# A two-layer streaming encoder: softmax weights scaled on VectorE ahead of the product, copies of q and k moved behind the previous pair, and another order of steps in stick-breaking attention

## Chip, core and metric

The kernel runs on one core of one Trainium2 chip. The metric is the device time of one execution in microseconds (us). Engines are named as in the profile: PE is TensorE (matmuls and transposes), DVE is VectorE, ACT is ScalarE, POOL is GpSimd, SP is SyncE. Each engine runs its own instructions in order and waits on semaphores for the others.

## The reference, cut to what matters

One inference step of two layers over 1024 prompt rows and 64 sample rows of width 1024. Layer 0 has two groups of eight heads behind one projection: A, softmax attention over a chunk's band with a bias, and B, stick-breaking attention. Layer 1 has C (latent attention, causal by chunk) and D (grouped queries, a window, a learned sink per head). Each layer then has an output projection with a residual and a gated feed-forward block.

```python
def softmax_attend(q, k, v, bias, mask, scale, sink=None):        # A, C and D
    s = einsum('...qgrd,...kgd->...grqk', q, k) * scale + bias
    s = where(mask, s, NEG_INF)
    p = softmax(s, axis=-1)                     # with a sink: one more column, then dropped
    return einsum('...grqk,...kgd->...qgrd', p, v)
...
def stick_breaking(q, k, v, q_pos, k_pos):                        # B
    z = einsum('bqhd,bkhd->bhqk', q, k) * (q.shape[-1] ** -0.5)
    vis = k_pos[None, :] < q_pos[:, None]
    log_beta = where(vis, log_sigmoid(z), NEG_INF)
    log_keep = where(vis, log_sigmoid(-z), 0.0)
    later = cumsum(log_keep, axis=3, reverse=True) - log_keep
    return einsum('bhqk,bkhd->bqhd', exp(log_beta + later), v)
```

## The kernel before

**Stages.** In the profiled execution the norm and the first projections end at 104 us; then come A (105 to 430), B (430 to 779), layer 0's output projection and feed-forward block, layer 1's projections, C (1910 to 2199), D (2199 to 2364), and the rest of layer 1. Outside A to D nothing is changed but the place of the copies for the first pairs. Each of the four stages handles its eight heads as four pairs, one after the other; a pair has nine query tiles (eight of 128 rows, one of 64), so 18 units of one tile and one head.

**One pair.** Every pair begins with `open`, a barrier of PE, ACT, DVE and POOL. Behind it, in A, B and C, ACT copies `q_next` to `q` (`move_scalar`, L364; in C two copies, L361 and L362) and DVE copies `k_next` to `k` (`move_vector`, L375; in C four copies, L371 and L372), and PE's first scores wait for both (`wait_moved`). While a pair runs, PE also computes the projections of the next pair piece by piece (`products`, L295 and L287) into one PSUM bank; a result can begin only when the one before it has been copied out of the bank (`leave`, on ACT L332 or DVE L333). The pieces stand at fixed places in PE's order, between scores, transposes and products with v. POOL splits the next pair's weights into two parts, six pieces a pair in A (L315).

**Softmax units (A, C, D).** PE computes scores (L638); DVE adds the bias and takes the row's maximum (`ve_front`, L887 and L891; in C L895 and L897); ACT takes exp in place in `wk` and sums the rows into `rowsum` (`sc_weights`, L781); PE transposes `wk` block by block into the two banks `pst` (`pe_turn`, L660), which ACT and DVE copy out in turn (`read_turned`, L796); PE multiplies by v (`pe_out`, L681). The weights are not normalised before that product. Instead DVE inverts the two sums of a tile and writes two diagonal matrices (`ve_diagonal`, L931 and L936; in A their buffer is called `over`), PE multiplies these by ones, which spreads the inverse along the output's columns (L673), ACT copies that to SBUF (`sc_output`, L762) and DVE multiplies output by it (`ve_keep`, L946). The next tile's output waits for `kept`.

**B.** `Sticks` cuts a pair into 26 items of up to 512 keys, two heads in alternation; wide tiles take two items a head, the later keys first, with a sum carried over. An item runs: scores on PE (L1068, with the causal mask L1075), on ACT the part above a limit (`sc_above`, L1151, a step of its own), on DVE the cap at that limit (`ve_cap`, L1195), on ACT exp and ln (`sc_logs`, L1158 and L1160), on DVE a scan and a subtraction (`ve_sum`, L1210 and L1215, which ends the use of the item's score bank, semaphore `mid`), on ACT exp (`sc_exp`, L1167), on PE transposes (L1087). There are four score banks, and every second step PE computes the scores of two items:

```python
if s % 2 == 0 and s + 2 < self.per: self.pe_two_scores(e, j, s + 2)
...
if i >= 4: e.wait_ge(self.mid, j * self.per + i - 2)
```

So at an even step s PE waits until DVE has ended `ve_sum` of item s-1, and then computes the scores of items s+2 and s+3. At step s DVE runs `ve_sum` of item s and behind it `ve_cap` of item s+2. In the last pair PE computes pieces of the output projection (L1331) in place of the next pair's.

Of the kernel before, what the change touches and what calls it, by code (L numbers as in the profile page):

```python
# [226 lines left out]
class Stream:  # L227
# [129 lines left out]
    def move_scalar(self, e, p):  # L357
        m = self.m
        self.wait_left(e, p, len(self.results))
# [6 lines left out]
    def move_vector(self, e, p):  # L366
        m = self.m
        self.wait_left(e, p, len(self.results))
# [34 lines left out]
class Attend:  # L403
# [7 lines left out]
    def __init__(self, nc, mem, kind, otile, io, stream=None, first=0):  # L411
# [18 lines left out]
        self.inv, self.diagonal, self.spread = sem("inverse"), sem("inverse_diagonal"), sem("inverse_spread")  # L430
# [220 lines left out]
    def pe_turn(self, e, j, u):  # L651
        m, nq = self.m, self.nq(u)
        e.wait_ge(self.probs, j * UNITS + u + 1)
# [10 lines left out]
    def pe_out(self, e, j, t, more):  # L664
# [4 lines left out]
        if self.kind != "B":  # L669
            e.wait_ge(self.diagonal, j * NQT + t + 1)  # L670
            m.apart(e)
            for h in range(2):
                e.matmul(m.po[HEAD * h:HEAD * h + HEAD, P:P + nq], m.ones[0:nq, 0:HEAD], m.diag[0:nq, h, 0:nq],  # L673
                         start=True, stop=True, skip_group_check=True)
# [12 lines left out]
    def scalar(self, e, j, more):  # L687
        m, kind, st = self.m, self.kind, self.stream
        self.open(e, j)
        if st:  # L690
            st.move_scalar(e, j + self.p0)
        else:
            e.activation(m.q[:, :], m.o[:, bass.ds(j + self.otile, 1), :], ACT.Copy).then_inc(self.qcopied, 1)
        if more:
            st.wait_moved(e, j + self.p0)
        for step in range(-1, UNITS + 2):
            self.leave_next(e, "s", j, step, more)
            splits = Stream.BY_TILE if kind == "A" else Stream.SPLITS
            if more and not st.latent and step in splits:
                st.split_high(e, j + self.p0, splits[step])  # L700
            if kind == "B":
# [6 lines left out]
            else:  # L708
                self.sc_weights(e, j, step + 1)
# [43 lines left out]
    def sc_output(self, e, j, t):  # L753

        m = self.m
        nq, q0 = self.nq(2 * t), self.qcol(2 * t)
        e.wait_ge(self.out, j * NQT + t + 1)
        if self.kind == "B":
            m.apart(e)
            e.activation(m.o[:, bass.ds(j + self.otile, 1), q0:q0 + nq], m.po[:, 0:nq], ACT.Copy).then_inc(self.kept, 1)  # L760
        else:
            e.activation(m.spread[:, 0:nq], m.po[:, P:P + nq], ACT.Copy).then_inc(self.spread, 1)  # L762
# [68 lines left out]
    def vector(self, e, j, more):  # L831
        m, kind, st = self.m, self.kind, self.stream
        self.open(e, j)
        if st:
            if kind != "C":
                e.wait_ge(m.cache_in, (j + self.p0) * 32 + 32)
            st.move_vector(e, j + self.p0)
# [10 lines left out]
        for step in range(-1, UNITS + 2):  # L848
            self.leave_next(e, "v", j, step, more)
            if not more and self.tail and step <= UNITS:  # L850
# [6 lines left out]
            elif kind == "C":  # L857
                self.ve_front(e, j, step + 1)
            else:
# [5 lines left out]
            if kind != "B":  # L865
                if step % 2 and 0 < step < UNITS:
                    self.ve_diagonal(e, j, step // 2)
                if step >= 3 and step % 2:
                    self.ve_keep(e, j, (step - 3) // 2)
# [51 lines left out]
    def ve_diagonal(self, e, j, t):  # L921
# [1370 lines left out]
```

## Time and profile before

| | |
|---|---|
| time, median of 3 runs | 3289.34 us (3288.97 to 3292.38) |
| profiled execution: its time, its span | 3290.42 us, 3288.9 us |
| mean granted clock of PE | 0.97 of full speed |
| PE busy over the span | 3012.7 us, 92% |
| DVE, ACT, POOL busy | 54%, 30%, 20% |
| A, B, C, D together | 105 to 779 us and 1910 to 2364 us |

The span is the profiled execution's, and what lies outside it is 1.5 us. The 92% is a mean over stages with different limits, so the stages of the change have to be read one by one. A granted clock of 1.00 is 2.4 GHz, and 0.50 is 1.2 GHz.

### The profile page before, as it was taken

What the parts mean: (1) busy time and instruction counts of PE and PEld (TensorE: products, weight loads), DVE (VectorE), ACT (ScalarE), POOL (GpSimd) and SP (SyncE); (2) the same over time, 40 slices, a digit from 0 to 9 for tenths busy, and PEclk for the clock granted to TensorE, in tenths of its full rate; (3) what the DMA queues carried; (4) which work ended last, traced back from release to release, by engine and by line L of the source; (5) the groups of instructions that cost most, each with busy time, mean ns of one, the idle gap of its engine ahead of it and who ended that gap; (6) DMA issues with size and microseconds to landing.
All of it is one profiled execution on the core that took longest, in us unless ns stands there. A gap on an engine that the chain in (4) does not pass through costs nothing. (4 is left out here: it accounts for less than half of the span.)

```text
span 3288.9 us, 50368 instructions
## 1 busy us (share of the span) xinstructions
PE 3012.7 (92%) x17992; PEld 2628.5 (80%) x17992; DVE 1776.7 (54%) x3277; ACT 976.0 (30%) x2197; POOL 672.5 (20%) x376
## 2 busy tenths in 40 slices
PE   5888888889899999999989989988989999999996
PEld 4777777765699999999988845555569999999996
DVE  4333357775475555565565144455447555655565
ACT  3333367763321111111131033345332111111111
POOL 2111111100232223233231100000023223323330
PEclk8999999999999999999999999989999999999998
DMA  2111110100111111111111100000111111111111
GB/s 92 36 40 40 40 48 30 36 26 24 42 52 46 46 40 46 46 46 41 38 38 39 45 13 8 5 5 19 32 39 52 46 46 40 45 44 46 46 33 55
DMA packets 52794, 127.55 MB, mean 39 GB/s; under 512 B 11761, under 2 KB 19969, under 8 KB 52641
## 3 DMA queue, kind: packets, MB, share of 16 engines
q1 hardware_dynamic: 44160, 108.33, 10.4%
q0 software_dynamic: 5312, 16.80, 1.5%
q8 instruction: 120, 1.97, 0.3%
q10 hardware_dynamic: 3168, 0.18, 0.1%
q14 instruction: 34, 0.27, 0.0%
HBM read 111.52 MB, written 13.76 MB: 38 GB/s over the span
## 5 line engine op out<-in xcount | busy, mean ns | idle before, releaser
L1457 PE MATMUL ps<-hh,wh 128*128 128x384 f32 (+1 forms) x2112 | 698.2, 331 | 28.9 <-POOL wl L1578 17.9
L1457 PE MATMUL ps<-hl,wh 128*128 128x384 f32 (+1 forms) x2112 | 696.6, 330 | 0.0
L1457 PE MATMUL ps<-hh,wl 128*128 128x384 f32 (+1 forms) x2112 | 695.9, 330 | 0.0
L1578 POOL TENSOR_TENSOR wl<-raw,wh 128x1024 fp32r<-128x1024 f32 x132 | 382.4, 2897 | 1013.4 <-ACT wh L1512 1013.4
L1457 PEld LDWEIGHTS ps<-hh,wh 128*128 128x128 f32 x2112 | 400.5, 190 | 33.8 <-POOL wl L1578 18.9
L1457 PEld LDWEIGHTS ps<-hh,wl 128*128 128x128 f32 x2112 | 400.6, 190 | 0.0
L1457 PEld LDWEIGHTS ps<-hl,wh 128*128 128x128 f32 x2112 | 399.2, 189 | 0.4
L1512 ACT ACTIVATE wh<-raw 128x1024 fp32r<-128x1024 f32 x132 | 138.6, 1050 | 427.5 <-PE pot L1478 295.9
L295 PE MATMUL pot<-hh_mix,wh_mix 128*128 128x384 f32 (+1 forms) x576 | 209.7, 364 | 41.3 <-ACT q_next L332 15.4
L1522 ACT ACTIVATE tail<-u 128x2 f32<-128x2 f32 x88 | 17.9, 203 | 713.2 <-DVE u L1632 713.2
L1650 DVE SCALAR_TENSOR_TENSOR gates<-u,par,gates 128x1090 f32<-128x1090 f32 x88 | 203.9, 2317 | 3.1
L295 PE MATMUL pot<-hl_mix,wh_mix 128*128 128x384 f32 (+1 forms) x576 | 193.6, 336 | 0.0
L295 PE MATMUL pot<-hh_mix,wl_mix 128*128 128x384 f32 (+1 forms) x576 | 193.2, 335 | 0.0
L1665 DVE TENSOR_TENSOR x<-pst,x 128x384 f32<-128x384 f32 (+1 forms) x264 | 139.6, 535 | 92.6 <-PE pst L1478 90.8
L1478 PE MATMUL pst<-gh,wh 128*128 128x322 f32 (+1 forms) x528 | 175.6, 333 | 14.5 <-DVE x L1665 14.5
L1478 PE MATMUL pst<-gl,wh 128*128 128x322 f32 (+1 forms) x528 | 173.7, 329 | 0.0
L1478 PE MATMUL pst<-gh,wl 128*128 128x322 f32 (+1 forms) x528 | 173.3, 328 | 0.0
L1631 DVE TENSOR_TENSOR u<-ps,rms_ffn 128x256 f32<-128x256 f32 x88 | 37.4, 425 | 244.8 <-PE ps L1457 244.7
L315 POOL TENSOR_TENSOR wl_mix<-w,wh_mix 128x512 fp32r<-128x512 f32 x50 | 65.2, 1308 | 494.1 <-ACT wh_mix L309 494.1
L295 PEld LDWEIGHTS pot<-hh_mix,wh_mix 128*128 128x128 f32 x576 | 112.4, 195 | 65.3 <-issue 30.5
L1629 DVE TENSOR_TENSOR u<-ps,rms_ffn 128x384 f32<-128x384 f32 x176 | 96.8, 552 | 122.3 <-PE ps L1457 122.1
L796 ACT ACTIVATE pt<-pst 128x128 f32<-128x128 f32 (+4 forms) x216 | 87.1, 413 | 212.9 <-PE pst L660 148.8
(285 smaller groups left out, 6141.2 us busy)
## 6 DMA issues: line engine op xcount, KB each, us to landing
raw<-in_ffn_w SPq DMA_DIRECT2D x132, 512.0 KB, 3.3
w<-in_w SPq DMA_DIRECT2D x64, 256.0 KB, 2.6
raw_mix<-in_w SPq DMA_DIRECT2D x12, 512.0 KB, 3.5
w<-in_w_out SPq DMA_DIRECT2D x16, 256.0 KB, 2.7
strip<-in_bias POOLq DMA_DIRECT2D x5, 640.0 KB, 4.2
x<-in_x SPq DMA_DIRECT2D x4, 768.0 KB, 9.5
out_y<-x SPq DMA_DIRECT2D x2, 1536.0 KB, 6.3
out_bv<-vt POOLq DMA_DIRECT2D x4, 512.0 KB, 3.0
```

Of the source, the lines that this page charges most:

```text
L295: mm = e.matmul(m.pnext[:, 0:b - a], y[:, half % 3, at], x[:, k, a:b], start=start, stop=last and y is m.wl)
L315: e.tensor_tensor(m.wl[:, i % 3, :], m.w[:, i % 3, :], m.wh[:, i % 3, :].bitcast(F32), ALU.subtract).then_inc(self.low, 1)
L796: return e.activation(dst, src, ACT.Copy) if who == "s" else e.tensor_copy(dst, src)
L1457: mm = e.matmul(bank[:, 0:b - a], w[:, n % 3, k * P:(k + 1) * P], x[:, k, a:b], start=k == 0 and first, stop=k == KT - 1 and w is m.wl)
L1478: mm = e.matmul(bank[:, 0:b - a], w[:, n % 3, col:col + P], x[:, 2 * par + k, a:b], start=k == 0 and first, stop=k == 1 and w is m.wl)
L1512: e.activation(m.wh[:, s, :], m.raw[:, s, :], ACT.Copy).then_inc(self.high, 1)
L1522: e.activation(m.tail[:, g % 2, 2 * tile, :], row[:, SEQ:SEQ + 2], ACT.Copy)
L1578: e.tensor_tensor(m.wl[:, n % 3, :], m.raw[:, n % 3, :], m.wh[:, n % 3, :].bitcast(F32), ALU.subtract).then_inc(self.low, 1)
L1629: e.tensor_tensor(row[:, 2 + a:2 + b], bank[:, 0:b - a], rms[:, 0:b - a], ALU.mult).then_inc(self.left, 1)
L1631: e.tensor_tensor(row[:, 2 + a:2 + SEQ], bank[:, 0:SEQ - a], rms[:, 0:SEQ - a], ALU.mult)
L1650: e.scalar_tensor_tensor(out[:, :], row[:, 2:T + 2], w(2), out[:, :], ALU.mult, ALU.add).then_inc(self.conv, 1)
L1665: e.tensor_tensor(m.x[:, mt, a:b], bank[:, 0:b - a], m.x[:, mt, a:b], ALU.add).then_inc(self.banks_free, 1)
```

## The change

In A, C and D the spreading through diagonals goes: two PE matmuls a tile (four rows of the trace), DVE's two diagonals and its product, and ACT's copy of the spread inverse become a plain ACT copy of the output. In its place DVE inverts each unit's sum and scales the unit's weights in place (`ve_scale`, a tensor_scalar of the unit's whole width, up to 640 columns in A, 1024 in C, 256 in D), and `pe_turn` waits for `scaled` in place of `probs`. In A, DVE's scaling and the next front, and ACT's exp, come ahead of the copies out of the projection's bank. In A, B and C the copies of q and k for the next pair are made at the end of the pair before, behind its last scores, and the first ones ahead of the first pair. In B `sc_above` comes ahead of `sc_logs` and `ve_cap` ahead of `ve_sum` in a step, and reading a transposed item, the product with v and its copy come one step later.

```diff
     def move_scalar(self, e, p):
         m = self.m
-        self.wait_left(e, p, len(self.results))
+        self.wait_left(e, p, 3)
         if self.latent:
             e.activation(m.qh[0][0:HEAD, :], m.q_next[0:HEAD, :], ACT.Copy)
             e.activation(m.qh[1][0:HEAD, :], m.q_next[HEAD:P, :], ACT.Copy).then_inc(self.moved_s, 1)
@@ -365,7 +365,9 @@
 
     def move_vector(self, e, p):
         m = self.m
-        self.wait_left(e, p, len(self.results))
+        self.wait_left(e, p, 9 if self.latent else 6)
+        if not self.latent:
+            e.wait_ge(m.cache_in, p * 32 + 32)
...
     def pe_turn(self, e, j, u):
         m, nq = self.m, self.nq(u)
-        e.wait_ge(self.probs, j * UNITS + u + 1)
+        e.wait_ge(self.scaled, j * UNITS + u + 1)
...
         m, nq = self.m, self.nq(2 * t)
         if t:
             e.wait_ge(self.kept, j * NQT + t)
-        if self.kind != "B":
-            e.wait_ge(self.diagonal, j * NQT + t + 1)
-            m.apart(e)
-            for h in range(2):
-                e.matmul(m.po[HEAD * h:HEAD * h + HEAD, P:P + nq], m.ones[0:nq, 0:HEAD], m.diag[0:nq, h, 0:nq],
-                         start=True, stop=True, skip_group_check=True)
...
         for step in range(-1, UNITS + 2):
+            if kind == "A":
+                self.sc_weights(e, j, step + 1)
             self.leave_next(e, "s", j, step, more)
             splits = Stream.BY_TILE if kind == "A" else Stream.SPLITS
             if more and not st.latent and step in splits:
                 st.split_high(e, j + self.p0, splits[step])
+            if more and step == UNITS:
+                e.wait_ge(self.scores, j * UNITS + UNITS)
+                st.move_scalar(e, j + self.p0 + 1)
...
         e.wait_ge(self.out, j * NQT + t + 1)
-        if self.kind == "B":
-            m.apart(e)
-            e.activation(m.o[:, bass.ds(j + self.otile, 1), q0:q0 + nq], m.po[:, 0:nq], ACT.Copy).then_inc(self.kept, 1)
-        else:
-            e.activation(m.spread[:, 0:nq], m.po[:, P:P + nq], ACT.Copy).then_inc(self.spread, 1)
+        m.apart(e)
+        e.activation(m.o[:, bass.ds(j + self.otile, 1), q0:q0 + nq], m.po[:, 0:nq], ACT.Copy).then_inc(self.kept, 1)
...
         for step in range(-1, UNITS + 2):
+            if kind == "A":
+                self.ve_scale(e, j, step)
+                if step == -1:
+                    self.ve_front(e, j, 0)
+                self.ve_front(e, j, step + 2)
             self.leave_next(e, "v", j, step, more)
+            if more and step == UNITS:
+                e.wait_ge(self.scores, j * UNITS + UNITS)
+                if kind == "A":
+                    e.wait_ge(self.kv_out, j * 64 + 64)
+                st.move_vector(e, j + self.p0 + 1)
             if not more and self.tail and step <= UNITS:
                 self.tail.leave(e, j if kind == "D" else 0, step)
             if kind == "B":
@@ -855,18 +858,16 @@
                 self.ve_front(e, j, step + 1)
                 self.read_unit(e, "v", j, step - 1, more)
             elif kind == "C":
+                self.ve_scale(e, j, step)
                 self.ve_front(e, j, step + 1)
-            else:
+            elif kind == "D":
+                self.ve_scale(e, j, step)
                 if step == -1:
                     self.ve_front(e, j, 0)
                 self.ve_front(e, j, step + 2)
             if step == -1:
                 self.read_v(e, "v", j)
             if kind != "B":
-                if step % 2 and 0 < step < UNITS:
-                    self.ve_diagonal(e, j, step // 2)
-                if step >= 3 and step % 2:
-                    self.ve_keep(e, j, (step - 3) // 2)
...
+    def ve_scale(self, e, j, u):
+
+        if not 0 <= u < UNITS:
+            return
         m, kind = self.m, self.kind
-        nq, s8 = self.nq(2 * t), (2 * t) % 8
-        total = m.rowsum[0:nq, s8:s8 + 2]
+        nq, w, s8 = self.nq(u), self.keys(u)[1] - self.keys(u)[0], u % 8
+        total = m.rowsum[0:nq, s8:s8 + 1]
+        wk = self.wk(u)[0:nq, 0:w]
         per = 2 if kind == "D" else 1
-        e.wait_ge(self.probs, j * UNITS + 2 * t + 2)
+        e.wait_ge(self.probs, j * UNITS + u + 1)
         if kind == "D":
-            e.tensor_tensor(total, total, m.esink[0:nq, s8:s8 + 2], ALU.add).then_inc(self.inv, 1)
-            e.wait_ge(self.inv, j * per * NQT + per * t + 1)
+            e.tensor_tensor(total, total, m.esink[0:nq, s8:s8 + 1], ALU.add).then_inc(self.inv, 1)
+            e.wait_ge(self.inv, j * per * UNITS + per * u + 1)
         e.reciprocal(total, total).then_inc(self.inv, 1)
-        e.wait_ge(self.inv, j * per * NQT + per * t + per)
-        if t:
-            e.wait_ge(self.out, j * NQT + t)
-        for h in range(2):
-            ins = e.tensor_scalar(m.diag[0:nq, h, 0:nq], m.ident[0:nq, 0:nq], total[:, h:h + 1], None, ALU.mult)
-        ins.then_inc(self.diagonal, 1)
-
-    def ve_keep(self, e, j, t):
-
-        m = self.m
-        nq, q0 = self.nq(2 * t), self.qcol(2 * t)
-        e.wait_ge(self.out, j * NQT + t + 1)
-        e.wait_ge(self.spread, j * NQT + t + 1)
-        m.apart(e)
-        e.tensor_tensor(m.o[:, bass.ds(j + self.otile, 1), q0:q0 + nq].rearrange("p a c -> p (a c)"), m.po[:, 0:nq],
-                        m.spread[:, 0:nq], ALU.mult).then_inc(self.kept, 1)
+        e.wait_ge(self.inv, j * per * UNITS + per * u + per)
+        e.tensor_scalar(wk, wk, total, None, ALU.mult).then_inc(self.scaled, 1)
...
-        for s in range(-2, self.per + 3):
+        for s in range(-2, self.per + 4):
...
-            if s - 3 in self.ends:
-                self.pe_out(e, j, self.ends[s - 3], more)
+            if s - 4 in self.ends:
+                self.pe_out(e, j, self.ends[s - 4], more)
...
+            if self.items[i][0]:
+                e.wait_ge(self.out, j * NQT + self.items[i][0])
...
+            if more and s == self.per:
+                e.wait_ge(self.scores, j * self.per + self.per)
+                st.move_scalar(e, j + self.p0 + 1)
+            self.sc_above(e, j, s + 2)
             self.sc_logs(e, j, s + 1)
-            self.sc_above(e, j, s + 2)
             self.sc_exp(e, j, s - 1)
             if s == -2:
                 self.read_v(e, "s", j)
-            self.read_item(e, "s", j, s - 2, more)
-            if s - 4 in self.ends:
-                self.sc_output(e, j, self.ends[s - 4])
+            self.read_item(e, "s", j, s - 3, more)
+            if s - 5 in self.ends:
+                self.sc_output(e, j, self.ends[s - 5])
...
+            if more and s == self.per + 1:
+                e.wait_ge(self.scores, j * self.per + self.per)
+                e.wait_ge(self.kv_out, j * 64 + 64)
+                st.move_vector(e, j + self.p0 + 1)
+            self.ve_cap(e, j, s + 2)
             self.ve_sum(e, j, s)
-            self.ve_cap(e, j, s + 2)
             if s == -2:
                 self.read_v(e, "v", j)
-            self.read_item(e, "v", j, s - 2, more)
+            self.read_item(e, "v", j, s - 3, more)
```

VectorE's order in A, inside a pair where the tiles grow from 512 to 640 keys. Before:

```order
L333 COPY k_next<-pot 128x384 [waits projected0]
L887 ISA wk,mx<-ps,strip 128x640 [waits A_turned]
L887 ISA mx 128x1
L891 TENSOR_SCALAR negmax<-mx 128x1 [waits A_vector_part]
L931 RECIPROCAL rowsum<-rowsum 128x2 [waits A_probs]
L936 TENSOR_SCALAR over<-ident,rowsum 128x128 [waits A_out,A_inverse]
L936 TENSOR_SCALAR over<-ident,rowsum 128x128
L946 ISA [waits A_out,A_inverse_spread]
L946 TENSOR_TENSOR o<-po,over 128x128
L887 ISA wk,mx<-ps,strip 128x640 [waits A_turned]
```

Here `k_next<-pot` copies a projection's result out of its bank, the two ISA rows and L891 are the front (maximum and its negative), `over` is the diagonal, and L946 is the output's product. After:

```order
L935 RECIPROCAL rowsum<-rowsum 128x1 [waits A_probs]
L937 TENSOR_SCALAR wk<-wk,rowsum 128x512 [waits A_inverse]
L888 ISA wk,mx<-ps,strip 128x640 [waits A_turned]
L888 ISA mx 128x1
L892 TENSOR_SCALAR negmax<-mx 128x1 [waits A_vector_part]
L333 COPY k_next<-pot 128x384 [waits projected0]
```

The diagonals and the product are gone, the scale of a unit stands directly ahead of the next unit's front, and the copy out of the bank has moved behind both.

VectorE's order in B, two items inside a pair. Before (L1210 is the scan, printed by its opcode's family, L1215 the subtraction, L1195 the cap, L796 the reading of a transposed item; a REGISTER_ALU row only carries a wait):

```order
L1210 SCALAR_TENSOR_TENSOR strip<-strip,mx 128x512 [waits B_logs,B_carried]
L1215 TENSOR_TENSOR strip<-ps,strip 128x512 [waits B_mid_part]
L1195 TENSOR_SCALAR wk<-ps 128x384 [waits B_turned,B_above_cut]
L1210 SCALAR_TENSOR_TENSOR wk<-wk,mx,over 128x512 [waits B_logs,B_carried]
L1215 TENSOR_TENSOR wk<-ps,wk 128x512 [waits B_mid_part]
L1194 REGISTER_ALU [waits B_above_cut]
L1195 TENSOR_SCALAR wk<-ps 128x384 [waits B_turned]
L796 COPY o<-pst 128x256 [waits B_turned]
L1210 SCALAR_TENSOR_TENSOR wk<-wk,over 128x384 [waits B_logs]
```

After, the same operations (L1206, L1211, L1191 and L793):

```order
L1191 TENSOR_SCALAR wk<-ps 128x384 [waits B_turned]
L1206 SCALAR_TENSOR_TENSOR strip<-strip,mx 128x512 [waits B_logs,B_carried]
L1211 TENSOR_TENSOR strip<-ps,strip 128x512 [waits B_mid_part]
L793 COPY o<-pst 128x512 [waits B_turned,B_out]
L1190 REGISTER_ALU [waits B_above_cut]
L1191 TENSOR_SCALAR wk<-ps 128x384 [waits B_turned]
L1206 SCALAR_TENSOR_TENSOR wk<-wk,mx,over 128x512 [waits B_logs,B_carried]
L1211 TENSOR_TENSOR wk<-ps,wk 128x512 [waits B_mid_part]
```

The cap of an item, with its wait for ACT's part above the limit, has moved ahead of the scan and subtraction that stood in front of it; now it follows directly on the subtraction of the step before.

## Rows read from the trace of the kernel before

**Rows 1.** One pair of A, B, C by windows (us; busy, count; clock).
```profile
185.50:266.80 81.30, 70.80 (x513) 59.73 (x513) 29.35 (x108) 30.60 (x81) 11.49 (x13) 0.94 0.13 40
518.30:605.50 87.20, 77.05 (x549) 62.30 (x549) 62.22 (x108) 63.16 (x143) 11.35 (x12) 0.98 0.11 34
1985.80:2063.00 77.20, 70.19 (x425) 42.84 (x425) 37.27 (x99) 29.82 (x75) 0.00 (x0) 0.93 0.03 8
```

**Rows 2.** TensorE's waits in A: total us, times, longest.
```profile
PE ps L638 <- DVE negmax L891: 13.1, 12, 1.1
PE ps L638 <- ACT q L364: 13.1, 4, 4.1
PE po L673 <- DVE o L946: 12.4, 12, 1.7
PE po L681 <- ACT o L796: 3.3, 8, 0.5
```

**Rows 3.** TensorE's timeline in A, second pair: start, duration us.
```profile
220.56 1.35 PE L638 MATMUL ps<-k,q 64*128 64x512 f32 x8 [1.14 <-DVE negmax L891]
222.63 0.44 PE L673 MATMUL po<-over,ones 128*64 128x128 f32 x4 [0.73 <-DVE o L946]
222.88 0.29 PE L681 MATMUL po<-pt,vtok 128*64 128x128 f32 x1
```

**Rows 4.** Timeline of VectorE and GpSimd in the same stretch of A.
```profile
219.01 0.56 DVE L333 COPY k_next<-pot 128x384 f32<-128x384 f32 x1 [4.62 <-PE pot L295]
219.49 0.81 DVE L887 CUSTOM_DVE_ANT_0 wk<-ps,strip 128x640 f32<-128x640 f32 x1
...
220.61 1.59 DVE L936 TENSOR_SCALAR over<-ident,rowsum 128x128 f32<-128x128 f32 x2
220.64 1.27 POOL L315 TENSOR_TENSOR wl_mix<-w,wh_mix 128x512 fp32r<-128x512 f32 x1 [5.71 <-ACT wh_mix L309]
```

**Rows 5.** One line of VectorE, in A: min/median/max ns.
```profile
L936 DVE TENSOR_SCALAR over<-ident,rowsum x72: 239/282/1396, 114.9 to 423.1; 128x128 f32<-128x128 f32 x64, 64x64 f32<-64x64 f32 x8
```

**Rows 6.** The same for another line, whole run: min/median/max ns.
```profile
L1646 DVE TENSOR_SCALAR gates<-u,par x88: 847/849/1395, 905.4 to 3200.3; 128x1090 f32<-128x1090 f32 x88
```

**Rows 7.** Timeline where A's first pair gives way to its second.
```profile
183.43 1.25 POOL L315 TENSOR_TENSOR wl_mix<-w,wh_mix 128x512 fp32r<-128x512 f32 x1 [6.37 <-ACT wh_mix L309]
...
185.50 1.11 ACT L364 ACTIVATE q<-q_next 128x1090 f32<-128x1090 f32 x1 [1.54 <-POOLq L518]
...
186.67 0.80 PE L638 MATMUL ps<-k,q 64*128 64x128 f32 x4 [2.98 <-ACT q L364]
```

**Rows 8.** TensorE's waits in B, all four pairs.
```profile
PE ps L1068 <- ACT q L364: 9.3, 4, 3.1
```

**Rows 9.** Timeline where C's second pair gives way to its third.
```profile
2060.94 0.62 DVE L333 COPY flat<-pot 128x448 f32<-128x448 f32 x1 [1.73 <-PE pot L287]
...
2063.16 0.85 DVE L371 COPY flat<-kn_next 64x1344 f32<-64x1344 f32 x1 [0.63 <-POOLq L518]
...
2066.49 0.77 PE L638 MATMUL ps<-flat 96*128 96x128 f32 x2 [4.69 <-DVE flat L372]
```

**Rows 10.** B's first and last pair, item 4 to item 24, by windows.
```profile
529.67:590.01 60.34, 54.87 (x368) 43.10 (x367) 47.34 (x81) 48.22 (x105) 6.83 (x5) 1.00 0.08 22
701.70:769.55 67.85, 61.57 (x317) 36.82 (x316) 52.87 (x92) 45.28 (x97) 0.00 (x0) 1.00 0.06 16
```

**Rows 11.** Timeline of B's last pair, from an item's end to a limit.
```profile
760.00 0.69 DVE L1215 TENSOR_TENSOR strip<-ps,strip 128x512 f32<-128x512 f32 x1
...
760.75 1.13 PE L1068 MATMUL ps<-k,q 64*128 64x512 f32 x4 [0.30 <-DVE strip L1215]
...
761.73 0.67 ACT L1151 ACTIVATE over<-ps,cut 128x512 f32<-128x512 f32 x1
```

**Rows 12.** Windows behind A's and B's handover: the clock.
```profile
184.80:195.00 10.20, 8.05 (x29) 6.28 (x30) 3.63 (x14) 2.85 (x7) 3.28 (x6) 0.50 0.39 129
519.30:522.70 3.40, 3.20 (x15) 2.97 (x16) 0.29 (x1) 0.87 (x3) 1.96 (x4) 0.50 0.67 263
```

More of the change, by code:

```diff
@@ L429, in __init__ @@
         self.out, self.kept = sem("out"), sem("output_kept")
-        self.inv, self.diagonal, self.spread = sem("inverse"), sem("inverse_diagonal"), sem("inverse_spread")
+        self.inv, self.scaled = sem("inverse"), sem("scaled")
         self.qcopied = sem("q_copied")
@@ L689, in scalar @@
         self.open(e, j)
-        if st:
-            st.move_scalar(e, j + self.p0)
-        else:
+        if not st:
             e.activation(m.q[:, :], m.o[:, bass.ds(j + self.otile, 1), :], ACT.Copy).then_inc(self.qcopied, 1)
@@ L708, in scalar @@
             else:
-                self.sc_weights(e, j, step + 1)
+                if kind != "A":
+                    self.sc_weights(e, j, step + 1)
                 if step >= 2 and step % 2 == 0:
@@ L833, in vector @@
         self.open(e, j)
[L834 to L837, printed above, removed]
         if kind == "A":
@@ L857, in vector @@
             elif kind == "C":
+                self.ve_scale(e, j, step)
                 self.ve_front(e, j, step + 1)
-            else:
+            elif kind == "D":
+                self.ve_scale(e, j, step)
                 if step == -1:
@@ L919, in ve_sticks @@
         e.tensor_tensor(wk, self.m.ps[u % 2][0:nq, 0:w], wk, ALU.subtract).then_inc(self.mid, 1)
-    def ve_diagonal(self, e, j, t):
+    def ve_scale(self, e, j, u):
+        if not 0 <= u < UNITS:
+            return
         m, kind = self.m, self.kind
-        nq, s8 = self.nq(2 * t), (2 * t) % 8
-        total = m.rowsum[0:nq, s8:s8 + 2]
+        nq, w, s8 = self.nq(u), self.keys(u)[1] - self.keys(u)[0], u % 8
+        total = m.rowsum[0:nq, s8:s8 + 1]
+        wk = self.wk(u)[0:nq, 0:w]
         per = 2 if kind == "D" else 1
-        e.wait_ge(self.probs, j * UNITS + 2 * t + 2)
+        e.wait_ge(self.probs, j * UNITS + u + 1)
         if kind == "D":
-            e.tensor_tensor(total, total, m.esink[0:nq, s8:s8 + 2], ALU.add).then_inc(self.inv, 1)
-            e.wait_ge(self.inv, j * per * NQT + per * t + 1)
+            e.tensor_tensor(total, total, m.esink[0:nq, s8:s8 + 1], ALU.add).then_inc(self.inv, 1)
+            e.wait_ge(self.inv, j * per * UNITS + per * u + 1)
         e.reciprocal(total, total).then_inc(self.inv, 1)
-        e.wait_ge(self.inv, j * per * NQT + per * t + per)
-        if t:
-            e.wait_ge(self.out, j * NQT + t)
-        for h in range(2):
-            ins = e.tensor_scalar(m.diag[0:nq, h, 0:nq], m.ident[0:nq, 0:nq], total[:, h:h + 1], None, ALU.mult)
-        ins.then_inc(self.diagonal, 1)
-    def ve_keep(self, e, j, t):
-        m = self.m
-        nq, q0 = self.nq(2 * t), self.qcol(2 * t)
-        e.wait_ge(self.out, j * NQT + t + 1)
-        e.wait_ge(self.spread, j * NQT + t + 1)
-        m.apart(e)
-        e.tensor_tensor(m.o[:, bass.ds(j + self.otile, 1), q0:q0 + nq].rearrange("p a c -> p (a c)"), m.po[:, 0:nq],
-                        m.spread[:, 0:nq], ALU.mult).then_inc(self.kept, 1)
+        e.wait_ge(self.inv, j * per * UNITS + per * u + per)
+        e.tensor_scalar(wk, wk, total, None, ALU.mult).then_inc(self.scaled, 1)
     def gpsimd(self, e, j, more):
@@ L1122, in scalar @@
         self.open(e, j)
-        st.move_scalar(e, j + self.p0)
         if more:
             st.wait_moved(e, j + self.p0)
-        for s in range(-2, self.per + 5):
+        for s in range(-2, self.per + 6):
             if more:
@@ L1171, in vector @@
         self.open(e, j)
-        e.wait_ge(m.cache_in, (j + self.p0) * 32 + 32)
-        st.move_vector(e, j + self.p0)
         if more:
             st.wait_moved(e, j + self.p0)
-        for s in range(-2, self.per + 5):
+        for s in range(-2, self.per + 6):
             if more:
@@ L1897, in _ @@
                     st.first(e, "s")
+                    st.move_scalar(e, 0)
                     a.pairs(e, a.scalar)
@@ L1917, in _ @@
                     st.first(e, "v")
+                    st.move_vector(e, 0)
                     a.pairs(e, a.vector)
@@ L2103, in _ @@
                     st.first(e, "s")
+                    st.move_scalar(e, 0)
                     c.pairs(e, c.scalar, last=True)
@@ L2136, in _ @@
                         e.tensor_copy(m.kh[h][HEAD:HEAD + C_ROPE, :], m.kp[HEAD:HEAD + C_ROPE, :])
+                    st.move_vector(e, 0)
                     c.pairs(e, c.vector, last=True)
```

## The prediction

> **What bounds the kernel now.** I read the busy times by windows of one pair first. PE is busy for 70.8 of 81.3 us in a pair of A, 77.1 of 87.2 in B and 70.2 of 77.2 in C [rows 1]: PE is the bound, and what the change can give is PE's own removed work and its idle 7 to 10.5 us a pair. DVE is far from full in A and C (29 of 81, 37 of 77); in B it and ACT reach 62 and 63 of 87, so B is the stage in which their order can matter.
>
> Then I read PE's waits. In A the idle time has four parts: scores that wait for the front's maximum, scores at the head of a pair that wait for the copy of q, the diagonal products that wait for the previous output to be kept, and products with v that wait for a transposed block to be read [rows 2]. The timeline shows why the first two kinds of wait inside a pair exist. DVE's front of 0.81 us stands behind the copy out of the projection's bank (219.01), and that copy waits 4.62 us for PE to end the result [rows 4]; so PE's next scores wait 1.14 us for the front, and 0.73 us later for DVE's output product, which is behind the diagonals [rows 3]. In B one large wait is the head of the pair [rows 8]; the rest of its idle 10 us lies in small pieces.
>
> **A, inside a pair.** Removed per pair: the waits for the maximum, 13.1/4 = 3.3 us, and for `kept`, 12.4/4 = 3.1 us [rows 2], and nine groups of four diagonal matmuls, of which each moves the next row by 222.88 - 222.63 = 0.25 us [rows 3]; with a slower one here and there I take 0.27, 2.4 us together. The maximum's wait goes because the front no longer stands behind the bank's copy; that copy then comes about 1.5 us later and PE's next piece of a projection wants the bank only after the transposes and the other products, so I cost it at nothing (if that cover were gone, up to 1 us a tile). `kept` is now one ACT copy behind the product, a tile earlier than it is asked for.
>
> Added: DVE's inversion and scale per unit, ahead of the transposes. No row has a tensor_scalar of 640 columns from SBUF; the nearest are 1090 columns with a median of 0.849 us [rows 6] and 128 columns with 0.282 [rows 5]. On the line between them, an estimate, 640 columns take 0.59 us, 1024 columns 0.81, 256 columns 0.36; the bounds are the two rows themselves. The inversion adds about 0.15. That lies between exp and the transposes of a unit, but PE has a piece of projection or a product with v there (some 2 us for each), and DVE with fronts and scales is not half full, so I take it as covered. At the last tile nothing is left to cover: its product with v waits for exp, scale, transpose and reading, where I leave 0.8 us, and 0.3 us of the removed groups fall into waits for a read block that stay [rows 2]. Sum per pair -3.3 - 3.1 - 2.4 + 1.1 = -7.7, for four pairs -30.9.
>
> **The heads of pairs.** In A PE is idle for 2.98 us there: POOL's last split ends at 184.68, the barrier passes, ACT starts q's copy of 1.11 us at 185.50, and the scores start at 186.67 [rows 7]. The copies now run before POOL's split is over, so the scores can start at about 185.6: -1.05, four times (three inside A and the one to B), -4. At B's three heads the wait is (9.3 - 3.1)/3 = 2.1 us [rows 8], and the same 1.1 goes: -3.3. In C the four copies on DVE begin at 2063.16 though the last copy out of the bank ended at 2061.56, and the scores start at 2066.49 [rows 9]; begun right away they end at about 2064.9, and with the barrier behind them the scores come at 2065.3: -1.2, three times, -3.6. The copies at the end of the pair before cost nothing, since DVE there has only the last read blocks and the keeping; if they come ahead of such a read block, it is late by 0.86 us at most.
>
> **C and D.** The groups of diagonal matmuls again: nine a pair, 0.25 to 0.35 us; in C's first three pairs -3.0 each, in its last, where waits for read blocks take half of it, -1.5; in D, 36 groups and -9, since a tenth falls into waits that stay. The scale in C's full tiles (0.81, with 0.15 for the inversion) stands between an exp and transposes that come two matmul blocks later, and in D it is 0.36. C then gives -9 - 1.5 - 3.6 = -14.1, D -9.
>
> **B, the loss.** At an even step PE's scores of items s+2 and s+3 wait for the end of `ve_sum` of item s-1. Before, DVE goes on with `ve_sum` of item s, some 2 us, while PE computes these scores and ACT cuts the part above; then the cap comes. After, the cap of s+2 is DVE's next instruction behind the subtraction that releases its scores, and everything between is DVE's idle time. The rows show that way in one piece: the subtraction ends at 760.69, PE starts at 760.75, ACT's `sc_above` at 761.73, and it ends at 762.40 [rows 11], so 1.74 us from the subtraction to the cap. That is for 512 columns. With the causal mask, which comes behind both heads' scores, I estimate 2.0 (384) to 2.35 (512) from the same durations; for narrow items 1.33 to 1.7. The ten turns from item 4 to item 24 sum to 18.7 us. In that window DVE is busy 47.3 of 60.3 us, PE 54.9, ACT 48.2 [rows 10]. DVE's new length is 47.3 + 18.7 = 66, and 2 more where PE is late for once or ACT's other work comes ahead of the second `sc_above`: 68, which is +7.7. PE's idle time there is hidden under that. For the three pairs of that kind +8 each, +24. In the last pair DVE has 52.9 of 67.9 [rows 10]; with 18.7, less some 2 to 3 for its copies to `x`, which can fill turns (an estimate), it comes to 69 to 70: +2. The later reading, product and output copy of a tile are off this cycle, and I cost them at nothing. B together: +26 (bounds: -5 a pair, if of PE's idle 10.1 us only the head and 3 us at the end stay and no turn comes, to +15 a pair, if ACT makes DVE wait 0.7 us at each odd step too).
>
> **The clock.** Behind the head of A's second pair PE has a granted clock of 0.50 for 10.2 us, behind a head of B for 3.4 us [rows 12]; both follow on an idle PE. Shorter heads could give some of that back (10 us in all, if it went everywhere), and new idle stretches in B could cost some. I take the two as cancelling.
>
> **The sum.** -30.9 - 4 - 3.3 - 14.1 - 9 + 26 = -35.3. The profiled execution took 3290.4 us, so 3255.1; it lies 1.1 us above the median of the runs, and I predict 3254.
>
> **A rule that speaks against it.** DVE's 128-column diagonals have a median of 0.282 us in A and a longest of 1.396 [rows 5], and the two at 220.61 took 1.59 us beside a split on POOL that began at 220.64 and took 1.27 [rows 4]: a split can hold a tensor_scalar up. The Trainium skill, "SBUF — State Buffer", section "Who interferes with whom", says why: a tensor_scalar in a two-port mode and a GpSimd instruction shut each other out for the whole instruction. The trace agrees, and by that rule the scale, an instruction of the same kind, would be held at any of the six splits of a pair, which is the second rival below.
>
> **The rivals.** (1) *B does not lose.* If PE keeps the bound (54.9 of 60.3 us) and DVE's turns hide under it, B changes by nothing: 3254 - 26 = 3228, with 5 us of PE's waits gone in three pairs 3213. For it: PE is busier than DVE. Against: the cap and the scan stand in one queue, and DVE's 47.3 leaves room for 13 us of the 18.7. Chance 0.13. (2) *The scale is held in A.* Four pairs have 24 splits; each could hold a scale by its 1.27 us [rows 4], of which some 0.5 is covered: 24 x 0.75 = 18, 3272. If the transposes in C and D wait as well, 0.15 us for each of 144 units, it is 22 more, 3294, and the gain is gone. For it: the slow diagonals of rows 5. Against: eighteen scales of 0.6 us fill 11 of a pair's 81 us, so that chance meetings are two or three a pair, not six. Chance 0.15, a fifth of it at no change or beyond. (3) *Slower than before: the clock falls in B.* Each of the 40 turns leaves PE idle for about 68 - 55 = 13 us in ten, 1.3 us each; if each brings the half clock that the 2.1 us at a head brought, 3.4 us long [rows 12], PE loses 1.7 us a turn, and scores that take twice as long put at least 1 us of it straight into DVE's turn: 40 x 1 to 1.7 = 40 to 68, hence 3294 to 3322. It decides from 0.9 us a turn on (35/40). Against: 1.3 is less than 2.1, and inside pairs the windows show 1.00 [rows 10]. Chance 0.10.
>
> **How the numbers follow.** The forecast has 0.62. Its own range, from B's +4 to +12 a pair in the three pairs (-12 to +12), the scale's price and the clock's 10, is 3238 to 3274. For 8 in 10 it is drawn to 3222 below, which takes in most of rival 1, and 3286 above, which takes in rival 2. A measurement here tells 0.2%, 6.6 us, from no change. Faster by more: the forecast almost wholly (0.60), rival 1 (0.13), most of rival 2 (0.08), 0.81, which I lower to 0.77, since the sum is of many small covers. Same: 0.08. Slower: rival 3 and the ends of the others, 0.15.
>
> **What would show it.** Right: in A no wait of scores for L892 above 1 us in a pair and none for `kept`; heads of 2 us in A and 1 us in B; C's pairs near 73 us and D's shorter by 2.3; in B pairs of 95 us, with DVE's cap (L1191) waiting for ACT's part above some 18 us in ten turns and PE waiting for the subtraction (L1211). Wrong: pairs of B at 87 us or less, transposes in A or C that wait for the scale (L937), or a clock below 0.9 in B's inner windows.

## The result, and the profile after

The changed kernel takes 3296.24 us (median of 15 runs, 3292.16 to 3301.13) against 3289.64 us before (15 runs). The ratio is 1.0019, with a 95% interval from 1.0010 to 1.0027: slower by less than 0.3%, where 1.1% faster was forecast. The profiled execution took 3297.85 us, its span is 3296.3 us.

That the whole hardly moves hides large moves of both signs. The starts of the first scores of each stage, read from both traces, cut the span into parts (the first scores of A itself come 0.4 us earlier than before):

| stretch | before, us | after, us | change | forecast |
|---|---|---|---|---|
| A, four pairs | 326.2 | 287.4 | -38.8 | -34.9 |
| B, first three pairs | 261.4 | 310.6 | +49.2 | +20.7 |
| B's last pair, and all up to C | 1220.2 | 1227.8 | +7.6 | +2 |
| C, four pairs | 286.7 | 277.6 | -9.2 | -14.1 |
| D, and all behind it | 1088.7 | 1087.7 | -1.0 | -9 |

One pair of A, B and C by windows, as in [rows 1] (length, busy time of PE, PE's weight loads, DVE, ACT and POOL with counts, then the granted clock; the last two columns, DMA share and GB/s, are not used here):

```profile
177.44:248.85 71.41, 66.98 (x478) 57.34 (x478) 31.26 (x108) 30.18 (x80) 11.80 (x13) 0.94 0.15 46
496.55:598.79 102.24, 82.20 (x550) 65.90 (x550) 61.64 (x108) 63.73 (x142) 11.60 (x12) 0.93 0.09 29
2004.66:2077.14 72.48, 66.22 (x389) 40.07 (x390) 41.90 (x99) 29.14 (x74) 0.00 (x0) 0.98 0.03 9
```

A pair of A became 10 us shorter, and PE is busy for 67.0 of its 71.4 us. A pair of B became 15 us longer. DVE and ACT do the same work there as before (61.6 and 63.7 us), PE is busy 5 us longer for the same matmuls, and the clock went from 0.98 to 0.93. PE's waits in A (total us, times, longest) answer to [rows 2]: the waits for the maximum and for `kept` are gone, and the head's wait now ends with the barrier.

```profile
PE ps L640 <- POOLq L520: 6.7, 3, 2.3
PE po L677 <- ACT o L793: 5.5, 8, 0.8
PE ps L640 <- ACTq L520: 3.9, 1, 3.9
```

PE's waits in B, all four pairs, before and then after:

```profile
PE ps L1068 <- DVE wk L1215: 7.8, 12, 1.5
PE pot L295 <- DVE k_next L333: 7.6, 6, 1.3
...
PE pot L295 <- DVE q_next L333: 0.6, 3, 0.2
```

```profile
PE ps L1058 <- DVE wk L1211: 21.1, 23, 2.0
PE pot L295 <- DVE k_next L333: 15.8, 6, 2.7
PE po L1090 <- DVE o L793: 11.5, 15, 1.1
PE pot L295 <- DVE q_next L333: 6.7, 3, 2.2
```

Two kinds of wait have grown: scores that wait for the subtraction (L1215, now L1211), and pieces of the next projection (L295) that wait up to 2.7 us for DVE's copy out of their bank (L333). DVE's own waits from item 4 to item 24 of the second pair show where its time went. (The first row of [rows 10] is the same stretch before; it too is of the second pair, not of the first.)

```profile
DVE wk L1191 <- ACT over L1145: 12.8, 6, 2.5
DVE wk L1191 <- ACT strip L1145: 6.4, 4, 4.0
DVE strip L1191 <- ACT strip L1145: 4.3, 1, 4.3
DVE strip L1191 <- ACT over L1145: 2.0, 1, 2.0
```

The cap waits 25.5 us for ACT's part above the limit, all but 0.7 of it in even steps, in a stretch of 74.0 us that took 60.3 before. Before, it waited 12.0 us there, 9.6 of it in odd steps. DVE's work in the stretch is 47.3 us both times; after, work and waits together fill 72.8 of the 74.0 us, so DVE's queue sets the length there. One turn and what follows it, from DVE's, ACT's and PE's timelines (start, duration, engine, idle time before it):

```profile
452.94 0.69 DVE L1211 TENSOR_TENSOR wk<-ps,wk 128x512 f32<-128x512 f32 x1
455.66 0.69 DVE L1191 TENSOR_SCALAR wk<-ps 128x512 f32<-128x512 f32 x1 [2.02 <-ACT over L1145]
456.27 0.95 DVE L1206 TENSOR_TENSOR_SCAN wk<-wk,over 128x384 f32<-128x384 f32 x1
...
457.44 0.56 DVE L1211 TENSOR_TENSOR wk<-ps,wk 128x384 f32<-128x384 f32 x1
457.92 0.41 DVE L793 COPY o<-pst 128x256 f32<-128x256 f32 x1
458.25 0.54 DVE L333 COPY k_next<-pot 128x256 f32<-128x256 f32 x2
```

```profile
454.85 0.69 ACT L1145 ACTIVATE over<-ps,cut 128x512 f32<-128x512 f32 x1 [1.52 <-PE ps L1058]
```

```profile
453.69 0.70 PE L1058 MATMUL ps<-k,q 64*128 64x512 f32 x2 [0.49 <-DVE wk L1211]
...
458.92 0.53 PE L295 MATMUL pot<-hh_mix,wh_mix 128*128 128x384 f32 x1 [2.58 <-DVE k_next L333]
...
461.81 0.96 PE L1077 MATMUL pst<-ident,wk 128*128 128x128 f32 x4
462.69 0.70 PE L1058 MATMUL ps<-k,q 64*128 64x512 f32 x2
```

First the turn, as forecast: subtraction to 453.63, scores 453.69, part above 454.85, cap 455.66. Then a second loss. The copy `k_next<-pot` stands in DVE's queue behind that cap, the scan, the subtraction and a reading, so it comes at 458.25, and PE has stood still for 2.58 us. Its nine matmuls then start 0.32 us apart, and the windows of PE's idle stretch and of the one behind it say why:

```profile
456.40:458.90 2.50, 0.00 (x0) 0.00 (x0) 2.43 (x7) 2.47 (x7) 1.11 (x1) 1.00 0.00 0
458.90:462.30 3.40, 3.38 (x12) 3.29 (x13) 2.06 (x4) 1.98 (x4) 1.43 (x2) 0.53 0.28 77
```

At half the clock PE ends this step at 462.7, while DVE's next subtraction ended at 461.04, and the scores of the next turn are late because of PE.

### The profile page after: what moved, and what is told of

Same layout as the page of the kernel before. It is cut to its first block and busy times, and to the rows that moved or that the text cites. A ratio compares the mean times of both kernels' runs of the same rounds, so it can differ in the third digit from the quotient of the medians.

```text
span 3296.3 us, 49394 instructions
## 1 busy us (share of the span) xinstructions
PE 3002.1 (91%) x17560; PEld 2617.1 (79%) x17560; DVE 1807.9 (55%) x3313; ACT 973.5 (30%) x2197; POOL 674.6 (20%) x376
## 5 line engine op out<-in xcount | busy, mean ns | idle before, releaser
L295 PE MATMUL pot<-hh_mix,wh_mix 128*128 128x384 f32 (+1 forms) x576 | 214.6, 373 | 56.3 <-DVE k_next L333 17.1
L295 PE MATMUL pot<-hh_mix,wl_mix 128*128 128x384 f32 (+1 forms) x576 | 198.9, 345 | 0.0
L295 PE MATMUL pot<-hl_mix,wh_mix 128*128 128x384 f32 (+1 forms) x576 | 198.7, 345 | 0.0
L295 PEld LDWEIGHTS pot<-hh_mix,wh_mix 128*128 128x128 f32 x576 | 115.4, 200 | 81.1 <-issue 35.9
L793 ACT ACTIVATE pt<-pst 128x128 f32<-128x128 f32 (+4 forms) x216 | 87.0, 412 | 198.3 <-PE pst L662 138.4
```

The source lines that it names most:

```text
L295: mm = e.matmul(m.pnext[:, 0:b - a], y[:, half % 3, at], x[:, k, a:b], start=start, stop=last and y is m.wl)
L793: return e.activation(dst, src, ACT.Copy) if who == "s" else e.tensor_copy(dst, src)
```

## The experiments

All times are medians, and ratios are to the kernel before on the same chip. Pairs of B are the first three, from first scores to first scores; 87.7, 87.2 and 86.6 us before, 103.9, 102.2 and 104.4 after.

**Both orders in B put back.**

```diff
-            self.sc_above(e, j, s + 2)
             self.sc_logs(e, j, s + 1)
+            self.sc_above(e, j, s + 2)
...
-            self.ve_cap(e, j, s + 2)
             self.ve_sum(e, j, s)
+            self.ve_cap(e, j, s + 2)
```

> The changed kernel with B's two orders within a step put back (above behind logs, cap behind sum); everything else of the change stays. Theory, the turn on VectorE: pairs of B fall from 102-104 us to 86-88, the whole from 3296 to 3237-3243, ratio to before 0.984-0.986. Rival, the later reading and the later product with v, or the copies at the pair's end, make B long: pairs of B stay at 98 us or more, the whole at 3280-3296.

Measured: 3223.65 us, ratio 0.9801 (0.9784 to 0.9817), pairs of B 85.2, 83.1 and 83.8 us. The two swaps are the whole loss in B, and more: without them B is faster than before, by 2.5 to 4 us a pair. The time lies 13 us below the range expected, because the rest of the change gains in B too.

**Only VectorE's order put back.** The second half of the diff above.

> The changed kernel with only VectorE's order in B put back (cap behind sum), ScalarE's stays (above ahead of logs). Theory, the turn on VectorE: nearly all of the loss goes, pairs of B 86-90 us, the whole 3237-3250. Rival, ScalarE's order is at fault (it waits for scores while logs could run): pairs of B stay at 98 us or more, the whole above 3280.

Measured: 3218.81 us, ratio 0.9788 (0.9772 to 0.9805), the fastest of all and 18 us below the range expected, with pairs of 84.2, 82.3 and 81.6 us. ScalarE's new order does no harm; it gives another 1 to 2 us a pair. The second pair by windows, and DVE's waits from item 4 to 24 in it:

```profile
475.66:557.91 82.25, 75.59 (x549) 61.08 (x550) 62.06 (x108) 62.54 (x142) 11.68 (x12) 1.00 0.11 36
```

```profile
DVE wk L1191 <- ACT over L1145: 4.1, 5, 1.4
DVE strip L1191 <- ACT strip L1145: 1.6, 1, 1.6
DVE strip L1191 <- ACT over L1145: 1.4, 1, 1.4
...
DVE wk L1191 <- ACT strip L1145: 0.6, 2, 0.3
```

The same work, the caps' waits down from 25.5 to 7.7 us, PE at the full clock through the pair and busy for 75.6 of 82.3 us: PE is the bound again.

**The two swaps alone, in the kernel before.**

> The kernel before with only the two swaps in B (above ahead of logs, cap ahead of sum); reading, product and copies stay where they were. Theory, the turn on VectorE: pairs of B grow from 87 to 100-105 us, A, C and D stay, the whole 3340-3352, ratio 1.015-1.019. Rival, the loss needs the later reading or the moved copies: within 10 us of 3290.

Measured: 3367.59 us, ratio 1.0240 (1.0223 to 1.0257), pairs of 107.2, 107.0 and 106.0 us; A, C and D as before. The loss needs nothing but the swaps. It is larger than expected, 19 to 20 us a pair. In the changed kernel the two swaps cost about the same, 19 to 21 a pair against the run with both orders put back; there the rest of the change hides a part of it.

**DVE's copy out of the bank one place earlier**, in the changed kernel with its new order:

```diff
-            if more:
-                self.leave_result(e, "v", j, s)
...
             self.ve_cap(e, j, s + 2)
+            if more:
+                self.leave_result(e, "v", j, s + 1)
             self.ve_sum(e, j, s)
```

> The changed kernel with VectorE's copies out of the projection bank in B one place earlier: between the cap and the sum of the even step, not at the head of the odd step. Theory, of the 15-16 us a pair some 6 are TensorE's wait of 2-2.7 us for these copies and the half clock behind it: the three periods of 8.9-9.7 us become 7.2-7.8, the granted clock inside a pair goes from 0.91 to 0.98 or more, pairs of B 96-98 us, the whole 3274-3282. Rival, the turns alone make the whole loss, or the clock falls in the turns themselves: pairs stay at 101-104 us, the whole 3290-3297.

Measured: 3279.28 us, ratio 0.9969 (0.9957 to 0.9982), pairs of 97.9, 98.1 and 99.8 us. PE's waits for `k_next` in the first three pairs fell to the second row here (15.8 us after):

```profile
PE ps L1058 <- DVE wk L1211: 24.1, 26, 1.9
...
PE pot L295 <- DVE k_next L333: 3.4, 6, 0.6
```

So 17 us, 4 to 6 a pair, are the late copies with the half clock behind them; what each of the two costs alone is not shown. The other 10 to 13 us a pair stay, with the turns. In the second pair the caps still wait 22.2 us, 21.6 of it at the ten even steps: 2.0 to 2.5 us at eight of them, 1.5 at one of 128 columns, and 3.2 at one whose scores ran at half clock. One point missed: the pairs' clock is 0.97, 0.95 and 0.93, below the 0.98 expected. With the copies early the clock falls at turns. In the second pair it does so behind PE's waits of 1.4, 1.4 and 1.9 us for the subtraction, and not behind one of 1.2. One of them, and the window behind it:

```profile
510.84 0.49 PE L1058 MATMUL ps<-k,q 64*128 64x128 f32 x4 [1.41 <-DVE wk L1211]
```

```profile
511.97:515.38 3.41, 3.41 (x16) 3.37 (x15) 2.85 (x6) 3.20 (x9) 0.00 (x0) 0.50 0.00 0
```

**Cap ahead of sum in odd steps only, and in even steps only.** Which place costs?

```diff
-            self.ve_cap(e, j, s + 2)
+            if s % 2:                      # the other run: s % 2 == 0
+                self.ve_cap(e, j, s + 2)
             self.ve_sum(e, j, s)
+            if s % 2 == 0:                 # the other run: s % 2
+                self.ve_cap(e, j, s + 2)
```

> The changed kernel, with cap ahead of sum only in odd steps; in even steps, where TensorE's scores wait for the sum just ended, the cap stands behind the sum again. Theory, only the even steps have the exposed turn: the loss goes, pairs of B 81-86 us, the whole 3212-3235. Rival, a cap ahead of the sum costs in every step: half of the loss stays, pairs of B 91-95 us, the whole 3250-3262.

> The changed kernel, with cap ahead of sum only in even steps (the counterpart of the run with odd steps). Theory: what counts is what stands between the odd step's sum, which releases the score banks, and the even step's cap. Here it is one cap of 0.4-0.7 us, so of the turn of 2.0-2.45 us some 1.5 us stay exposed, ten times a pair: 57 us (the ten turns with the old order) plus 13-16, pairs of B 95-99 us, the whole 3262-3282. Rival, each parity costs the same half of the loss, as the run with odd steps suggests: pairs of B 90-93 us, the whole 3245-3258.

Measured: odd steps 3252.69 us, ratio 0.9886 (0.9870 to 0.9903), pairs of 90.5, 90.9 and 89.2; even steps 3280.94 us, ratio 0.9972 (0.9961 to 0.9984), pairs of 101.2, 99.1 and 98.4. The first fell to the rival's side: I had thought an odd step free, and it costs 6 to 9 us a pair against VectorE's old order. The reason is in the waits of its caps, in the second pair from item 4 to 24:

```profile
DVE wk L1194 <- ACT over L1145: 6.0, 9, 1.2
DVE wk L1194 <- ACT strip L1145: 4.8, 5, 1.3
DVE strip L1194 <- ACT over L1145: 3.6, 3, 1.3
DVE strip L1194 <- ACT strip L1145: 1.1, 1, 1.1
```

Of 15.5 us of waits, 9.5 are in odd steps (0.3 with the old order). There the cap, and its wait for ACT, stands ahead of the sum whose end releases the banks, so the release itself is late. PE's waits for it in the three pairs say so; with the old order there are none:

```profile
PE ps L1058 <- DVE wk L1214: 18.8, 21, 1.9
```

With the cap ahead in even steps the waits are 22.9 us, 1.5 to 2.3 us at eight of the ten, 3.1 and 4.4 at two that follow a late copy. The late copies are back, which put this run at the upper end of what was expected, and its first pair above it:

```profile
PE pot L295 <- DVE k_next L333: 15.9, 6, 2.7
...
PE pot L295 <- DVE vt L333: 7.4, 3, 2.5
PE pot L295 <- DVE q_next L333: 6.7, 3, 2.2
```

The two parities are thus two mechanisms, and they overlap: 6 to 9 and 17 us a pair alone, 20 to 23 together.

**The scale left out**, with VectorE's old order in B:

```diff
...
-        e.reciprocal(total, total).then_inc(self.inv, 1)
-        e.wait_ge(self.inv, j * per * UNITS + per * u + per)
-        e.tensor_scalar(wk, wk, total, None, ALU.mult).then_inc(self.scaled, 1)
...
+        e.reciprocal(total, total).then_inc(self.scaled, 1)
```

> VectorE's old order in B (as in the run with VectorE's order put back), and the scaling of the weights by the inverse sum left out in A, C and D, so that their outputs are not normalised; the inversion and its semaphore stay. If the scale lies beside other work in A, and what C and D gained less than forecast is taken by reads of transposed blocks: pairs of A 71-72 us, of D 39-40.5, of C 72.5-74 as with the scale, each within 0.4 us. Rival, the scale stands on the path: pairs of D at 38.8 or less and of C at 72 or less, of A at 69 or less, the whole 10 us or more below 3219.

Measured (one run): 3219.57 us. Pairs of A 72.0, 71.3 and 71.9 us, the same as with the scale to 0.1; of C 1.0, 0.5 and 0.2 us shorter; of D not shorter (40.5, 40.5, 39.9 against 39.3, 40.0, 40.6). The scale is hidden in A and D and costs 0.2 to 1 us a pair in C, where four transposes of the changed kernel waited for it, 2.2 us in all. D's missing gain is not the scale's.

**The copies of q and k back at the heads**, with VectorE's old order in B (`move_scalar` and `move_vector` behind the barrier, the calls at the pair's end and ahead of the first pair removed).

> VectorE's old order in B, and the copies of q and k back at the head of each pair, behind the barrier, in A, B and C. By the prediction's terms the moved copies are worth 4 in A, 3.3 in B and 3.6 in C, so 11 us less clock: 3226-3232 against 3219. Rival, the barrier and the idle TensorE at a head are what counts and the copies are hidden anyway: within 4 us of 3219.

Measured: 3233.36 us (3225.29 to 3236.98), ratio 0.9823 (0.9804 to 0.9842), 14.6 us above the run with the copies moved, or 11.5 by the two ratios, whose intervals just touch. PE's waits for scores at A's three inner heads, first with the copies at the head, then moved:

```profile
PE ps L640 <- ACT q L364: 9.0, 3, 3.0
```

```profile
PE ps L640 <- POOLq L520: 6.7, 3, 2.3
```

A head shrinks from 3.0 to 2.2 us in A, and by the same reading from 2.1 to 1.2 in B. The whole is near the forecast's terms (11 us). By stage only a part can be placed: A's pairs came out alike (70.3, 72.6, 71.9 against 72.0, 71.3, 71.9), B's are 0.8 to 2.5 us longer, C's first three 0.3 to 1.5.

**Old order and earlier copy out of the bank together.**

> VectorE's old order in B, and its copy out of the projection bank ahead of the reading of a transposed item, one place earlier than there. With that order the waits for these copies are 0.9 us at most, 3.8 us a pair, and no half clock follows inside a pair; a read block of 0.4-0.7 us stands in front of some of them. Theory: -1 to -3 us a pair, the whole 3210-3217. Rival, the product with v then waits for the later reading: no change, 3216-3222.

Measured: 3222.12 us (five runs, 3217.80 to 3225.57), ratio 0.9795 (0.9781 to 0.9808): no gain over VectorE's old order alone (0.9788), though the pairs of B came out a little shorter in the profiled executions (82.0, 82.0 and 81.3). PE's waits for these copies fell from 11.5 to 7.4 us in three pairs, but they were short (1.3 us at most) and brought no half clock, so there was little to win. The rival's reason is not seen: PE's waits ahead of the product with v stayed at 3.7 us.

## Why the prediction was wrong

**The step that failed is the term of B: +26 us, or +22.7 with B's heads; measured +56.8** (the second and third row of the first table). The mechanism was right: the cap stands directly behind the subtraction that releases its scores, which the timeline after shows in the very order that was forecast, and undoing that one swap gives the loss back. Its size was not. For items 4 to 24 the forecast added 47.3 us of DVE's work, 18.7 in ten turns and 2 more, 68 in all; the second pair after has 47.3, 25.5 in the caps' waits and 1.2 more, 74.0. And the swap takes away more than the table shows. Against the run with VectorE's old order it costs 75 us in B, because the rest of the change gains 18 us there, where only the 3.3 of the heads were forecast.

- *Ten turns of 18.7 us together.* They are 21.6 us a pair in the run with earlier copies, one of them stretched by half clock. The narrow and the plain 512-column turns were put too low: 2.2 us at 256 columns where at most 1.7 was put, and 2.0 where 1.74 was. The 1.74 was misread. In [rows 11] the scores at 760.75 are those of items 22 and 23, but behind the subtraction of item 19 DVE's old order has the cap of item 21. So the part above at 761.73 and the cap behind it are item 21's, whose scores PE had begun at 753.29; ACT came to it late, behind other work. The part above of item 22 comes at 764.36:

```profile
753.29 0.70 PE L1068 MATMUL ps<-k,q 64*128 64x512 f32 x2 [0.62 <-DVE wk L1215]
```

```profile
764.36 0.67 ACT L1151 ACTIVATE over<-ps,cut 128x512 f32<-128x512 f32 x1
```

  In the old order no cap stands directly behind the subtraction that releases its scores, so no row of before could price such a turn. That 1.74 lies near the measured 2.02 is luck. In all plain 512-column turns after, ACT's part above starts 1.16 us behind the scores (453.69 to 454.85), not the 0.98 read there.
- *"2 more where PE is late for once".* PE is late behind DVE's copies out of the projection's bank that now come behind a turn, three in each pair. Each costs a wait of 2.2 to 2.7 us, and behind seven of the nine in the first three pairs follows a stretch of 3.4 us at half clock. For it the cap waits 4.0 and 4.3 us in two of the ten turns of the second pair. The run with earlier copies prices wait and clock together: 4 to 6 us a pair. The copies were in the forecast only as something that fills turns; what waits for them was not followed.
- *"I take the two as cancelling"*, of the clock. They did not: a pair of B went from 0.98 to 0.93. The third rival had the clock fall in B but blamed the turns, at each of which PE would idle 1.3 us. In the changed kernel's second pair it falls at two of the copies, and of the turns only at the scores of item 24, ahead of which PE was idle for 1.9 us; the others left it idle for at most 1.2 us and stayed at 1.00. With the copies early it fell at turns that left PE idle for 1.4 us, so the rival's mechanism is real.

So the third rival's time, 3294 to 3322, holds the measured one, with a part of its mechanism: half clock in B, here mostly behind late copies.

**A was right**, and a little better than forecast: -38.8 against -34.9. Waits for the maximum and for `kept` are gone, and the heads shrank by 0.75 us each where 1.05 was forecast. The scale of 640 columns takes 0.554 us (0.59 estimated) and is covered, as leaving it out shows.

**The second rival's mechanism exists and costs nothing.** In A's groups by form, the 256-column scales have twice the mean of C's (busy us, mean ns):

```profile
L937 DVE TENSOR_SCALAR wk<-wk,rowsum 128x256 f32<-128x256 f32 x8 | 5.9, 742 | 0.3
```

```profile
L937 DVE TENSOR_SCALAR wk<-wk,rowsum 128x256 f32<-128x256 f32 x8 | 2.8, 354 | 0.3
```

One in A stands beside a split on POOL and ends with it:

```profile
190.03 1.28 POOL L315 TENSOR_TENSOR wl_mix<-w,wh_mix 128x512 fp32r<-128x512 f32 x1 [5.84 <-ACT wh_mix L309]
190.33 1.13 DVE L937 TENSOR_SCALAR wk<-wk,rowsum 128x256 f32<-128x256 f32 x1
```

It happens twice in each pair, as estimated, and the pair is no shorter without the scale, so its cover held. That a tensor_scalar in a two-port mode can be shut out for the length of GpSimd's instruction is the rule of the Trainium skill, "SBUF — State Buffer", section "Who interferes with whom", that the prediction weighed; the trace agrees, with a scale of some 0.35 us that took 1.13.

**C and D gained 10 us of 23.** C's heads shrank by 1.1 us, near the 1.2 of the forecast, but its last pair gained nothing, 57.8 us against 58.0. That goes with the granted clock: in the run with VectorE's old order, and in three others, the same code took 55.3. The changed kernel, then that run:

```profile
2150.79:2208.57 57.78, 49.48 (x329) 31.34 (x330) 31.24 (x82) 26.72 (x69) 0.00 (x0) 0.87 0.00 1
```

```profile
2075.43:2130.72 55.29, 45.61 (x330) 29.37 (x330) 30.87 (x82) 26.62 (x69) 0.00 (x0) 0.97 0.00 1
```

D and all behind it came out between 4.8 us shorter and 0.6 longer than before in the profiled executions with the same code for D, so only that it gained less than the 9 forecast is sure. I read the removed group of matmuls as having stood where PE now waits for the reading of the tile's last block; that is not shown. PE's waits ahead of the product with v are 3.9 us in D after (the profile names no releaser for them), and just as long without the scale, where the products with v and the diagonal ones together waited 1.8 us before. By that reading "a tenth falls into waits that stay" was too little; the rest of D's shortfall stays open.

With the measured parts the sum is -38.8 + 49.2 + 7.6 - 9.2 - 1.0 - 0.4 = +7.4 us, the difference of the two spans.

## What to carry to other kernels

When an in-order engine both releases a buffer and consumes what is computed into it next, list what stands in its queue between the release and the consumer: that is the time in which the producer's round trip is hidden, and moving the consumer up takes it away (here one swap of two lines, 2.4% of the whole). Then follow every other instruction that the delay pushes back, the small copies above all, to the engine that waits for it, because a wait of over 2 us on TensorE was mostly paid twice here, as idle time and as half clock. A time that does not move can hold a gain and a loss of equal size; compare stage by stage before calling a change neutral.

## What the hardware showed

PE's granted clock fell to 0.53 for 3.4 us behind an idle stretch of 2.5 us in the middle of a pair, where in B before it had fallen only behind the heads of pairs [rows 12]. Behind a wait of 2.2 us for such a copy it fell in the first pair of B and not in the second and third, behind 1.9 us at a turn it fell too, and with earlier copies behind 1.4 us, so the idle time alone does not decide. ACT's part above started 1.16 us behind PE's scores at each of the changed kernel's sixteen plain 512-column turns, with ACT standing idle before it. A tensor_scalar from SBUF to SBUF took 0.35 us for 256 columns, 0.554 for 640 and 0.754 for 1024, below the line drawn from other rows.
